# A two-layer decoder step: the indexer's queries from high and low parts, the splits and table loads of three stages moved

## The edit

- The `iq` weights are split like the others, and the iq product is made from `u2_hi` and `u2_lo`, three matmuls for one. Both parts of u are made tile by tile beside `u` (`make_u`, `low_of_u`), not in one piece behind it.
- A silu on one element stands behind the copy of `ikT`, ahead of the silu of `hq`.
- The decay of the recurrent states (`decay_states`) is taken out of `keep_head` and stands behind later copies.
- The HGRN2 head norm is made with tokens on partitions: mean columns for 4 heads, three small roots and reciprocals, and a spread by the identity. A warm root stands ahead.
- The first two FFN weight tiles of the second layer get two slots of their own (5 and 6) and are split ahead of the gate, not between its tiles.
- 12 small matmuls (`keep_going`) stand ahead of the last mean of each layer.

```diff
 def _ring():
         ring(2, ffn(1))
+        if L:
+            for n in range(2):
+                loads[n - len(ffn(1))] = ((L, "gateup1", n), 5 + n)
...
         def is_split(name):
-            return name is not None and name[1] in ("gateup1", "down1", "hf", "hq", "out", "gateup2", "down2", "ple")
+            return name is not None and name[1] in ("gateup1", "down1", "iq", "hf", "hq", "out", "gateup2", "down2", "ple")
...
             def load(name, parts):
-                if earlier is not None:
+                if SLOT_OF[name] in (5, 6):
+                    wait_of(sp, tile_done, name[0] - 1, "down2", 2 * KT - 1)
+                elif earlier is not None:
                     wait_of(sp, tile_done, *earlier)
...
@@ ScalarE @@
+                    if stage == 1:
+                        act.activation(u2_hi[:, j, :], src, ACT.Copy, scale=gains[:, norm, L, j:j + 1]
+                                       ).then_inc(*named(u2_hi_ready, L, j))
...
-                wait_of(act, u_ready, L, 1, KT - 1)
-                act.activation(u2_hi[:, :, :], u[:, :, :], ACT.Copy).then_inc(*named(u2_hi_ready, L))
...
+                act.activation(warm[:, :], eps[:, :], ACT.Silu).then_inc(*once(warmed))
...
                     act.activation(scaled[1][:, h, :], bank, ACT.Square).then_inc(*once(auxa_read))
+
+                def decay_states(h):
                     for b in range(SEQS):
...
                 keep_head(0)
+                decay_states(0)
                 keep_head(1)
...
+                decay_states(1)
...
+                warm_root()
                 split_hi((L, "out", 0))
                 keep_head(2)
...
+                decay_states(2)
                 keep_head(3)
-                act.wait_ge(inv_o_ready.sem, inv_o_ready.at(L, 1))
-                act.activation(inv_o[:, :], inv_o[:, :], ACT.Sqrt).then_inc(*once(r_o_ready))
+                act.wait_ge(auxd_done.sem, auxd_done.at(L, AUXD["ms_o"] + 1))
+                for t, (_, m) in enumerate(TOK_TILES):
+                    ins = act.activation(root_o[0:m, t, :], ps[0:m, (2, 7)[AUXD["ms_o"] % 2], HG * t:HG * t + HG],
+                                         ACT.Sqrt, bias=eps[0:m, 0:1])
+                ins.then_inc(*once(root_o_ready))
+                decay_states(3)
...
+                split_hi(ahead((L, "ple", 3), 1))
+                split_hi(ahead((L, "ple", 3), 2))
                 root_of(L, "x", 3)
...
-                    if j in (4, 6):
-                        split_hi(ahead((L, "ple", 3), j // 2 - 1))
...
@@ VectorE @@
+            def low_of_u(L, j):
+                wait_of(dve, u2_hi_ready, L, j)
+                dve.tensor_tensor(u2_lo[:, j, :], u[:, j, :], u2_hi[:, j, :].bitcast(F32), ALU.subtract
+                                  ).then_inc(*named(u2_lo_ready, L, j))
...
+                    if stage == 0 and j:
+                        low_of_u(L, j - 1)
+                if stage == 0:
+                    low_of_u(L, KT - 1)
...
-                dve.reciprocal(inv_o[:, :], inv_o[:, :]).then_inc(*once(inv_o_ready))
+                own(auxd_read, L, AUXD["ms_o"])
+                dve.wait_ge(root_o_ready.sem, root_o_ready.at(L, 1))
+                dve.sem_inc(*once(auxd_read))
+                for t, (_, m) in enumerate(TOK_TILES):
+                    ins = dve.reciprocal(r_o[0:m, t, :], root_o[0:m, t, :])
+                ins.then_inc(*once(r_o_ready))
...
+                split_lo(ahead((L, "ple", 3), 1))
                 column_of(L, "x", 3)
+                split_lo(ahead((L, "ple", 3), 2))
                 wait_of(dve, r_pre_ready, L, 3)
...
@@ TensorE @@
-                    wait_of(pe, u_ready, L, 1, c)
+                    wait_of(pe, u2_hi_ready, L, c)
                     for kind, i, k in tiles:
-                        ins = pe.matmul(ps[:, MIX_BANK[2 * i + k], 0:T], s[:, c, 128 * k:128 * k + 128], u[:, c, :],
-                                        start=(c == 0), stop=(c == KT - 1))
+                        for part in iq_parts[i]:
+                            pe.matmul(ps[:, MIX_BANK[2 * i + k], 0:T], part[:, c, 128 * k:128 * k + 128], u2_hi[:, c, :],
+                                      start=(c == 0 and part is iq_parts[i][0]), stop=False)
+                    wait_of(pe, u2_lo_ready, L, c)
+                    for kind, i, k in tiles:
+                        ins = pe.matmul(ps[:, MIX_BANK[2 * i + k], 0:T], iq_parts[i][0][:, c, 128 * k:128 * k + 128],
+                                        u2_lo[:, c, :], start=False, stop=(c == KT - 1))
...
+                    for t, (a, m) in enumerate(TOK_TILES):
+                        ins = pe.matmul(bank[0:m, HG * t + h:HG * t + h + 1], scaled[1][:, h, a:a + m],
+                                        mean_head[:, 0:1], start=(h == 0 and t == 0), stop=(h == HG - 1 and t == 2),
+                                        skip_group_check=True)
...
+                    for t, (a, m) in enumerate(TOK_TILES):
+                        ins = pe.matmul(bank[:, a:a + m], r_o[0:m, t, h:h + 1].to_broadcast([m, P]),
+                                        identity[0:m, 0:m], start=True, stop=True, skip_group_check=True)
...
+                wait_of(pe, gate_scaled, L, "ple", 2)
+                keep_going(2, 12)
                 mean(L, "y", 3, 0)
```

More of the change, by code:

```diff
@@ L53, in _ring @@
         ring(2, ffn(1))
+        if L:
+            for n in range(2):
+                loads[n - len(ffn(1))] = ((L, "gateup1", n), 5 + n)
         ring(0, [(L, kind, i) for kind in ("iq", "kvi") for i in range(2)])
-        loads.extend(((L, kind, i), i + (5 if kind == "hq" else 0))
+        loads.extend(((L, kind, i), i + (7 if kind == "hq" else 0))
                      for kind in ("hf", "hq", "q", "hi", "hgate") for i in range(2))
@@ L351, in build @@
         root, r_col = place("root", [P, 3]), place("r_col", [P, 3])
-        inv_o = place("inv_o", [P, T], at=cursor[0])
+        root_o = place("root_o", [P, 3, HG], at=cursor[0])
+        r_o = place("r_o", [P, 3, HG], at=cursor[0] + 64)
         sq = place("sq", [P, 4 * T + P - TS])
@@ L380, in build @@
         slots += [place(f"slot{i}", [P, WORDS], at=blocks_at + 4 * WORDS * b) for i, b in ((2, 1), (3, 2), (4, 3))]
-        slot_hi = [place(f"slot{i}_hi", [P, WORDS], F32R, at=blocks_at + 4 * WORDS * b)
-                   for i, b in enumerate((4, 5, 0, 3))]
-        slots += [place(f"slot{5 + i}", [P, WORDS], at=blocks_at + 4 * WORDS * (4 + i)) for i in range(2)]
+        beside = shared + 4 * KT * T
+        slots += [place(f"slot{5 + i}", [P, WORDS], at=beside + 4 * WORDS * i) for i in range(2)]
+        slot_hi = {i: place(f"slot{i}_hi", [P, WORDS], F32R, at=blocks_at + 4 * WORDS * b)
+                   for i, b in enumerate((4, 5, 0, 3))}
+        for i in range(2):
+            slot_hi[5 + i] = place(f"slot{5 + i}_hi", [P, WORDS], F32R, at=beside + 4 * WORDS * (2 + i))
+        slots += [place(f"slot{7 + i}", [P, WORDS], at=blocks_at + 4 * WORDS * (4 + i)) for i in range(2)]
         slot_lo = [place(f"slot{i}_lo", [P, WORDS], F32R, at=at) for i, at in enumerate(
             (slots_at, slots_at + 4 * WORDS, blocks_at + 4 * WORDS, blocks_at + 8 * WORDS, blocks_at + 12 * WORDS,
-             blocks_at + 16 * WORDS, blocks_at + 20 * WORDS))]
+             beside, beside + 4 * WORDS, blocks_at + 16 * WORDS, blocks_at + 20 * WORDS))]
         ple_raw, ple_lo = (place(f"ple_{a}", [P, WORDS], dt, at=ffn_small) for a, dt in (("raw", F32), ("lo", F32R)))
@@ L471, in build @@
         tokens_in = sig("tokens_in")
-        slot_in = [sig(f"slot{i}_in") for i in range(7)]
+        slot_in = [sig(f"slot{i}_in") for i in range(9)]
         ple_in = sig("ple_in")
@@ L505, in build @@
         v_own_ready = sig("v_own_ready")
-        o_ready, inv_o_ready, r_o_ready = sig("o_ready"), sig("inv_o_ready"), sig("r_o_ready")
+        root_o_ready, r_o_ready = sig("root_o_ready"), sig("r_o_ready")
         state_decayed, states_done = sig("state_decayed"), sig("states_done")
@@ L1302, in _ @@
                 norm_out(L, 0, 1)
-                wait_of(dve, u2_hi_ready, L)
-                dve.tensor_tensor(u2_lo[:, :, :], u[:, :, :], u2_hi[:, :, :].bitcast(F32), ALU.subtract
-                                  ).then_inc(*named(u2_lo_ready, L))
                 column_of(L, "x", 1)
@@ L1646, in _ @@
                         ple_y_of(j - 1)
-                    if j == 5:
-                        split_lo(ahead((L, "ple", 3), 1))
                 ple_y_of(KT - 1)
-                split_lo(ahead((L, "ple", 3), 2))
                 norm_out(L, 3, 7, (L + 1, 0, 0) if L + 1 < LAYERS else None)
@@ L1821, in feature_tile @@
                 if k == 0 and first == 0 and split:
-                    wait_of(pe, u2_lo_ready, L)
+                    wait_of(pe, u2_lo_ready, L, KT - 1)
                     wait_of(pe, lo_ready, L, kind, i)
@@ L1917, in _ @@
                 for i in range(2):
-                    wait_of(pe, slot_in[SLOT_OF[L, "iq", i]], L, "iq", i)
```

(22 more changed lines are left out.)

## The program it belongs to

```python
def decoder_layer(...):
    h = x + 0.5 * rmsnorm(swiglu(rmsnorm(x, n_f1_pre), w_f1_gate, w_f1_up, w_f1_down), n_f1_post)
    u = rmsnorm(h, n_mix_pre)
    q, k, v, iq, ik, iw, hq, hf, hi, hgate = jnp.split(u @ w_in, cuts, axis=-1)
    ...
    att = dsa_attention(q, k_all, v_all, iq, ik_all, iw, q_pos)
    o_hg, s_fin = hgrn2(hq, hf, hi, lb, s0)
    o_hg = rmsnorm(o_hg, hg_norm) * jax.nn.silu(hgate)
    mix = jnp.concatenate([att, o_hg], axis=-1) @ w_out
    h = h + rmsnorm(mix, n_mix_post)
    h = h + 0.5 * rmsnorm(swiglu(rmsnorm(h, n_f2_pre), w_f2_gate, w_f2_up, w_f2_down), n_f2_post)
    gate = jax.nn.sigmoid(rmsnorm(h, n_ple_pre) @ w_ple_gate)
    h = h + rmsnorm((p_emb @ w_ple_proj) * gate, n_ple_post)
```

## Baseline

| | |
|---|---|
| time, median of 3 | 1609.2 us |
| profiled execution, its own time | 1605.35 us |
| its span | 1603.3 us |
| TensorE busy | 1551.2 us (97%) |
| VectorE busy | 902.9 us (56%) |
| ScalarE busy | 626.7 us (39%) |
| GpSimd busy | 490.6 us (31%) |
| chain that ended last | TensorE 89%, ScalarE 5%, VectorE 4%, issue 1% |
| granted TensorE clock, mean of the span | 0.98 of full speed |

### One profiled run, no edit

The page is one execution under the profiler, slowest core; times in us unless marked ns, Lnnn a source line. Parts: engine busy times, 40 slices in busy tenths (PEclk is TensorE's granted clock), DMA queues, the critical chain, the costliest instruction groups (busy, mean ns, idle before and its releaser), DMA issues.

```text
span 1603.3 us, 24401 instructions
## 1 busy us (share of the span) xinstructions
PE 1551.2 (97%) x10092; PEld 1437.7 (90%) x10092; DVE 902.9 (56%) x1317; ACT 626.7 (39%) x904; POOL 490.6 (31%) x387
## 2 busy tenths in 40 slices
PE   6999999999999999999899999999999999999997
PEld 6999998778659999999899999978776799999996
DVE  4765433568754765543676553245886457564445
ACT  4433333332454533234653333333424454333363
POOL 2554301412102554400345541013321035453011
PEclk9999999999989999999999999999999799999998
DMA  8555455642145455455435544655311446555530
GB/s 234 138 155 140 125 155 128 177 112 63 53 104 137 135 146 144 126 176 172 106 98 142 156 133 142 163 150 139 90 53 34 131 106 172 144 158 146 151 124 34
DMA packets 375794, 208.03 MB, mean 130 GB/s; under 512 B 50426, under 2 KB 372900, under 8 KB 375556
## 3 DMA queue, kind: packets, MB, share of 16 engines
q1 hardware_dynamic: 373732, 199.13, 45.7%
q0 software_dynamic: 1664, 5.54, 1.1%
q10 hardware_dynamic: 288, 1.81, 0.3%
HBM read 199.60 MB, written 6.85 MB: 129 GB/s over the span
## 4 chain that ended last, share of the span: by engine, by line
PE 89%; ACT 5%; DVE 4%; issue 1%; DMA 0%; POOL 0%; SPq 0%; POOLq 0%; DVEq 0%; ACTq 0%
PE ps L1720 19%; PE ps L1721 19%; PE ps L1722 18%; PE ps L1711 4%; PE ps L1838 4%; PE ps L2010 2%; PE ps L1923 2%; PE ps L1686 1%; PE ps L1834 1%; PE ps L1835 1%; PE ps L1836 1%; PE ps L2218 1%; PE ps L2220 1%; PE ps L2222 1%; PE ps L2190 1%
## 5 line engine op out<-in xcount | busy, mean ns | idle before, releaser
L1168 DVE TENSOR_TENSOR slot_lo<-slot,slot_hi 128x2048 fp32r<-128x2048 f32 (+1 forms) x160 | 324.4, 2031 | 204.4 <-ACT slot_hi L859 204.3
L859 ACT ACTIVATE slot_hi<-slot 128x2048 fp32r<-128x2048 f32 (+1 forms) x160 | 272.7, 1705 | 398.6 <-DMA slot<-in_w_f_up 277.5
L1720 PE MATMUL ps<-u_hi,slot_hi 128*128 128x320 f32 x1344 | 419.3, 312 | 0.5 <-DVE slot_lo L1168 0.4
L1721 PE MATMUL ps<-u_lo,slot_hi 128*128 128x320 f32 x1344 | 414.2, 308 | 0.0
L1722 PE MATMUL ps<-u_hi,slot_lo 128*128 128x320 f32 x1344 | 413.4, 308 | 0.0
L725 POOL TENSOR_TENSOR hidden_tmp<-gate_out,up_out 128x320 f32<-128x320 f32 x88 | 225.2, 2559 | 266.7 <-ACT gate_out L924 266.4
L1720 PEld LDWEIGHTS ps<-u_hi,slot_hi 128*128 128x128 f32 x1344 | 252.1, 188 | 1.2 <-issue 1.2
L1722 PEld LDWEIGHTS ps<-u_hi,slot_lo 128*128 128x128 f32 x1344 | 252.4, 188 | 0.0
L1721 PEld LDWEIGHTS ps<-u_lo,slot_hi 128*128 128x128 f32 x1344 | 251.9, 187 | 0.0
L1721 PE MATMUL ps<-hidden_lo,slot_hi 128*128 128x320 f32 x704 | 217.8, 309 | 0.0
L1722 PE MATMUL ps<-hidden_hi,slot_lo 128*128 128x320 f32 x704 | 217.8, 309 | 0.0
(11 more groups left out here) (312 smaller groups left out, 2338.3 us busy)
## 6 DMA issues: line engine op xcount, KB each, us to landing
slot<-in_w_f_gate SPq DMA_DIRECT2D x88, 512.0 KB, 4.0
slot<-in_w_f_up SPq DMA_DIRECT2D x88, 512.0 KB, 5.3
slot<-in_w_f_down SPq DMA_DIRECT2D x64, 704.0 KB, 4.6
slot<-in_w_in SPq DMA_DIRECT2D x16, 1024.0 KB, 5.4
slot<-in_w_in SPq DMA_DIRECT2D x32, 256.0 KB, 4.4
slot<-in_w_ple_gate SPq DMA_DIRECT2D x8, 1024.0 KB, 5.2
state<-in_state_hgrn SPq DMA_DIRECT2D x8, 512.0 KB, 5.9
slot<-in_w_out SPq DMA_DIRECT2D x16, 256.0 KB, 4.1
```

What stands on the lines that cost most here:

```text
L859: act.activation(hi_of(name), slots[SLOT_OF[name]][:, 0:size_of(name)], ACT.Copy).then_inc(*named(hi_ready, *name))
L1168: dve.tensor_tensor(lo_of(name), slots[SLOT_OF[name]][:, 0:size_of(name)], hi_of(name).bitcast(F32), ALU.subtract).then_inc(*named(lo_read ...
L1720: pe.matmul(bank, hi(k), rhs_hi[k], start=(k == 0), stop=False)
L1721: pe.matmul(bank, hi(k), rhs_lo[k], start=False, stop=False)
```

## Forecast, written ahead of the run

The prediction took TensorE, busy for 97% of the span, as the bound. Savings of 8.5 us per layer, 17 in both, plus 6.5 at the layers' ends took 1609.2 to about 1586 us, range 1578 to 1596.

## On the chip

Run time went down by 0.99%.

The changed kernel takes 1594.93 us, median of 4 runs (1592.66 to 1595.9), beside 1610.43 us (1609.12 to 1612.17) for the kernel before. The ratio is 0.9901, with a 95% interval of 0.9884 to 0.9918. It is about 15.5 us faster.

What follows compares the result with a forecast made beforehand.

Steps and rivals of the forecast that it cites:

- The decay: Recurrent states' decay, 2.32 us ahead of the copies TensorE waits for, moves behind them; 2.1 us saved per layer.
- The head norm: HGRN2 head norm loses a 1.28 us table load and a wide reciprocal, VectorE still waiting; 1.6 us saved per layer.
- The indexer's queries from high and low parts: Indexer's query product: 96 split matmuls, about 13.5 us, replace 32 plain float32 ones of 17.47 us; 3.5 us taken per layer.
- The silu's table: Silu's table load, 1.28 us on the chain of waits, falls in idle time when loaded earlier.
- The end of the first layer: Weight splits leave the gate and fillers keep the clock up: 2.3 + 1.5 and about 1.7, 5.5 us saved.
- The end of the second layer: At the second layer's end, with no next weights to split, 1 us saved.
- The rival: Indexer's weights land late, splits delay last down tile's copy and root about 7 us per layer: about 1613 us; slower: 0.03.

## Review

### Why the prediction was right in direction, and wrong in its terms

The forecast was 1586 us, 24 us less; the kernel came to 1594.93, 15.5 us less. The direction held. The size did not: the time lies 1 us inside the upper end of the range (1578 to 1596), and it is there by luck, as errors of opposite sign hide in it. The decays and the end of the first layer gave more than forecast, the head norm and the queries less.

**What made the kernel faster.** Above all the later place of the decays. With only the second and third head's decays put back ahead of the copies, the kernel took 1606.09 us, 11.2 us more than the changed kernel. The second cause is the next layer's weight splits moved out of the gate: the stretch from the gate's mean to the next layer's first mean went from 44.79 to 38.03 us in the traces, and with the splits put back it took 44.80 us and the kernel 1598.04. In the traces the stretch with the silu, whose table is now loaded early, lost 1.4 and 1.5 us in the two layers; no run put the silu back alone.

The 12 us behind the second head's decay in the first layer of the kernel before, as a window (stretch, us, then busy time and instructions of PE, PEld, DVE, ACT, POOL, then granted clock, DMA share and GB/s):

```profile
437.00:449.00 12.00, 12.00 (x92) 5.70 (x90) 5.23 (x9) 1.37 (x4) 2.66 (x2) 0.73 0.08 23
```

**What took part of it back.** The new head norm. With the old one put back alone the kernel took 1587.19 us, 7.7 us less than with the new one. TensorE's spreads of the norm's factor over the features, before and after (the trace has two records for each matmul):

```profile
471.05 4.00 PE L2176 MATMUL ps<-inv_o,late_table 1*128 1x320 f32 x8 [1.50 <-ACT inv_o L1071]
```

```profile
463.80 7.11 PE L2214 MATMUL ps<-early_table,r_o 128*128 128x128 f32 x24 [0.71 <-DVE state L1559]
```

Point by point:

- *The decay, forecast 2.1 us a layer.* The mechanism, that TensorE waits for ScalarE's decay, was right, the term mis-sized: the stretch from the recurrence's products to the weighing of the values by the attention's probabilities, in which the wait stands, shrank by 5.05 us in each layer. The wait of 2.32 us was counted, but not the clock behind it: before, TensorE ran at a mean granted clock of 0.73 from 437 to 449 us, behind the wait, and at 1.00 there after the change. The forecast read only the wait's row. The Trainium skill's page "TensorE: Matmul & The Clock Gate" tells of two levels, 1.2 and 2.4 GHz, and of an idle TensorE falling to the lower (section "What's actually happening"). By that rule a wait on TensorE costs more than its length, and the trace agrees, with 0.50 at the lowest; that the clock fell in these traces without a recorded wait, too, is told in the last section.
- *The head norm (now made with tokens on partitions), forecast to save 1.6 us a layer.* This step failed, and with the wrong sign: its stretch, from the weighing of the values by the attention's probabilities to the same for the samples, grew by 4.1 and 5.6 us. The forecast counted the table load and the wide reciprocal as they went, and not what came for them: 12 means of one column (2.88 us on the chain; 4.33 in the second layer) and 12 spreads in plain float32, 7.11 us for what four matmuls had done in 4.00. Most of the difference in the spreads is clock again. In the first layer TensorE is at half clock from about 460 to 481 us, with the old norm from about 463 to 477. Fourteen filler matmuls a layer beside the new norm brought the clock back at 470 us, the spreads took 3.88 us, and the kernel 1586.33 us, 8.6 us less. In the traces the fillers made the norm's own stretch 1.4 us longer in each layer and the output product behind it 4.8 and 7.5 us shorter, at the full clock. So the time at half clock is what makes this place dear. Part of that was lost before as well: the output product took 37.75 and 42.50 us in the kernel before, and 34.83 and 34.85 with the fillers. The old norm with fillers was not run, so how much of the new norm's own 7.7 us is clock stays open, as does which of its parts makes the clock fall. And with the old norm put back its stretch was still 2.5 us longer than in the kernel before; in that trace VectorE reaches the norm only behind the third head's states, whose decay now comes later. No run shows that apart.
- *The indexer's queries from high and low parts, forecast 3.5 us a layer.* Right at its place: the product got 3.2 us shorter. (ScalarE and VectorE had more room beside it than assumed: 10.83 and 11.60 us busy of 18, TensorE 17.31.) But with the plain product put back the kernel took only 1.2 us more. The step that failed is that a shorter product ends the next stage sooner. There ScalarE waits for the `hf` weights, which it has to split before it copies the page transposes out of PSUM. Their load stood in the DMA queue behind 32 page loads that are issued one after another for 17.5 us from the last tile of x on (270.71 to 288.4 us), and the tile-wise low parts of u had made that tile later: the page loads start 14.20 us after the first FFN's mean, with the plain product and u's parts in one piece 12.32. With the two `hf` loads put ahead of the keys' pages, the kernel took 1589.66 us, 5.3 us less.
- *The silu's table, forecast 1.3 us a layer.* Held, as far as the traces show it: the stretch with the silu lost 1.42 and 1.54 us. The Trainium skill's page "ScalarE: Activation LUTs" gives about 1283 ns for a table load (section "What ACT_TABLE_LOAD costs"); the trace of before agrees with 1.28 us.
- *The end of the first layer, forecast 5.5 us.* The stretch from the gate's mean to the next layer's first mean gave 6.8. But one part of the reason did not hold: the filler matmuls were to keep the clock up. With the fillers kept and only the splits put back, the stretch was 44.80 us and the mean 2.72 us, as before. There the fillers end at 793.1 us, and the mean, which waits for the sum on GpSimd, starts at 797.15. With the splits moved the mean stands right behind the fillers and takes 1.24 us. What the fillers add there was not run apart; in the second layer of the kernel before, with no splits in the gate, no fillers and a wait of 2.42 us, the mean took 1.50.
- *The end of the second layer, where the fillers alone are new, forecast 1 us.* It gave 0.5.
- *The rival, that the indexer's weights land late and their splits hold up the root.* It did not happen: the first FFN's mean starts at 256.51 us, before at 256.80.

### What to carry to other kernels

A wait of TensorE is priced with the granted clock behind it: look at the windows after the wait, since the 2.3 us here were worth 5 in the trace. Many small matmuls are no saving in place of a few wide ones until the clock of the stretch behind them has been looked at, too. And before a product is made shorter, ask what the next stage waits for beside it: here a weight load stood in an in-order queue behind page loads, and moving two loads ahead freed most of what the arithmetic had won.

### What the runs showed of the hardware

- The scatter of one kernel goes with its mean granted clock. Of 25 executions of the kernel before, the four with 0.982 took 1601.92 to 1602.44 us, and the five above 1613 us had 0.974 or 0.975. The half-clock stretches in the mixer do not always end at the same place: from the samples' weighing to the output's mean took 37.75 us in the first layer and 42.50 in the second of one and the same execution, with the same work.
- At half clock, a busy TensorE did not always get its clock back soon. In the changed kernel's second layer it is busy for nearly all of 1235 to 1264 us, with one-column means, state products, spreads and the first part of the output product, and stays between 0.50 and 0.55. With fourteen fillers of 128x128, eight of them behind the state products and six between the means, it was back at 1.00 from 1245 us on.
- The clock also fell without a wait of that kind: from 1227 to 1235 us TensorE is recorded as busy for 7.75 of 8.00 us, at 1.00, and from 1235 to 1239 us, with the one-column means, for all 4.00, at 0.55. With the fillers between the means it fell as well, to 0.51 from 464 to 470 us, with TensorE busy for all of 458 to 470 us. Why it falls there, these runs do not show.
